# Summing squares on VectorE, and another spread of filler panels, in an eight-core decoder layer

**Profile.** The page is one execution under the profiler, slowest core; times in us unless marked ns, Lnnn a source line. Parts: engine busy times, 40 slices in busy tenths (PEclk is TensorE's granted clock), DMA queues, the critical chain, the costliest instruction groups (busy, mean ns, idle before and its releaser), DMA issues.

```text
span 995.4 us, 11632 instructions; the slowest of 8 cores (983.9 to 995.4 us)
## 1 busy us (share of the span) xinstructions
PE 872.0 (88%) x4403; PEld 513.4 (52%) x4403; DVE 628.0 (63%) x738; ACT 486.1 (49%) x593; POOL 52.9 (5%) x55
## 2 busy tenths in 40 slices
PE   1966788999999888988969899999999999989985
PEld 0422455888888633434435454545555545545553
DVE  0144324676756674243569787878888888878785
ACT  1212113512221374235266476767666776766664
POOL 1200000000000202000015200000000000000000
PEclk9978887999999987997979999999999999999998
DMA  8899999987898895897799999999999999999994
GB/s 274 285 311 327 311 310 316 289 296 277 282 296 286 270 308 153 262 346 268 254 327 330 323 340 323 343 328 341 332 332 332 328 338 326 341 321 343 320 334 152
DMA packets 86450, 302.96 MB, mean 304 GB/s; under 512 B 9922, under 2 KB 12255, under 8 KB 86190
## 3 DMA queue, kind: packets, MB, share of 16 engines
q1 hardware_dynamic: 84650, 297.41, 90.2%
q0 software_dynamic: 1456, 4.57, 2.0%
q10 hardware_dynamic: 288, 0.23, 0.1%
HBM read 300.31 MB, written 1.93 MB: 304 GB/s over the span
## 4 chain that ended last, share of the span: by engine, by line
PE 56%; DMA 26%; DVE 7%; ACT 6%; issue 3%; POOL 1%; SPq 1%; ACTq 0%; DVEq 0%
DMA RW<-in_weights 26%; PE PB L1325 15%; PE PB L1326 13%; PE PB L1327 13%; PE PB L1250 5%; ACT WH L617 3%; DVE WL L890 2%; PE PB L1335 2%; PE PB L1288 1%; DVE AD L911 1%; PE PB L1524 1%; PE PB L1377 1%; PE PB L1385 1%; PE PB L1371 1%; DVE WX L890 1%
## 5 line engine op out<-in xcount | busy, mean ns | idle before, releaser
L617 ACT ACTIVATE WH<-RW 128x1024 fp32r<-128x1024 f32 (+2 forms) x376 | 384.9, 1031 | 280.9 <-DMA RW<-in_weights 276.4
L890 DVE TENSOR_TENSOR WL<-RW,WH 128x1024 fp32r<-128x1024 f32 (+1 forms) x338 | 414.2, 1237 | 145.7 <-ACT WH L617 141.8
L1325 PE MATMUL PB<-WH,H2H 128*68 128x512 f32 x352 | 143.1, 407 | 11.1 <-DVE WL L890 10.2
L1326 PE MATMUL PB<-WH,H2L 128*68 128x512 f32 x352 | 138.9, 395 | 0.0
L1327 PE MATMUL PB<-WL,H2H 128*68 128x512 f32 x352 | 138.9, 395 | 0.0
L1250 PE MATMUL PB<-RW,CS 128*32 128x512 f32 x640 | 94.3, 673 | 18.2 <-DMA RW<-in_weights 18.2
L1325 PE MATMUL PB<-WH,HH 128*128 128x388 f32 (+1 forms) x272 | 96.9, 356 | 0.0
L1326 PE MATMUL PB<-WH,HL 128*128 128x388 f32 (+1 forms) x272 | 94.2, 346 | 0.0
L1327 PE MATMUL PB<-WX,HH 128*128 128x388 f32 x256 | 88.8, 347 | 0.0
L1325 PEld LDWEIGHTS PB<-WH,H2H 128*68 128x68 f32 x352 | 48.6, 138 | 69.6 <-DVE WL L890 42.8
L1325 PE MATMUL PB<-WH,AH 128*68 128x512 f32 x176 | 71.5, 406 | 9.3 <-DVE WL L890 9.1
(11 more groups left out here) (239 smaller groups left out, 823.7 us busy)
## 6 DMA issues: line engine op xcount, KB each, us to landing
RW<-in_weights SPq DMA_DIRECT2D x520, 512.0 KB, 9.2
RW<-in_weights SPq DMA_DIRECT2D x32, 388.0 KB, 7.9
RW<-in_weights SPq DMA_DIRECT2D x16, 384.0 KB, 5.7
XP<-in_x_t SPq DMA_DIRECT2D x4, 896.0 KB, 14.0
XO<-in_x_own_t SPq DMA_DIRECT2D x1, 664.0 KB, 6.2
G<-in_b_g SPq DMA_DIRECT2D x1, 512.0 KB
SS<-in_gla_state POOLq DMA_DIRECT2D x1, 512.0 KB, 12.3
G<-in_b_g POOLq DMA_DIRECT2D x1, 512.0 KB, 8.3
```

Of the source, the lines that this page charges most:

```text
L617: a.activation(WH[s % HIS][:, 0:w], RW[n % RAW][:, 0:w], ACT.Copy).then_inc(S["w_hi"], 1)
L890: d.tensor_tensor(low(n)[:, 0:w], RW[n % RAW][:, 0:w], WH[s % HIS][:, 0:w].bitcast(F32), ALU.subtract)\
L1325: e.matmul(out, h[:, k, cols], wh, start=first, stop=False)
L1326: e.matmul(out, l[:, k, cols], wh, start=False, stop=False)
```

**Timings so far.**

| | before |
|---|---|
| median of 3 runs | 1000.46 us (998.43 to 1002.99) |
| profiled execution, time / span of its slowest core | 997.2 / 995.4 us |
| spans of the eight cores | 983.9 to 995.4 us |
| PE (TensorE) busy | 872.0 us, 88% |
| DVE (VectorE) busy | 628.0 us, 63% |
| ACT (ScalarE) busy | 486.1 us, 49% |
| POOL (GpSimd) busy | 52.9 us, 5% |
| DMA | 302.96 MB, mean 304 GB/s |
| DMA share in the chain of waits | 26%, all of it weights |

**Task.**

```python
mod = jnp.dot(jax.nn.silu(c), w_ada[l]) + b_ada[l]
sh1, sc1, g1, sh2, sc2, g2 = jnp.split(mod[:, None, :], N_MOD, axis=-1)
h = rmsnorm(x, g_mix[l]) * (1 + sc1) + sh1        # mean of x*x over 2048 features
z = jnp.dot(h, w_in[l])                           # q k v | pool | gla q k v gate
...                                               # attention, pooling, gated linear attention
x = x + g1 * jnp.dot(mix, w_out[l])
h2 = rmsnorm(x, g_ffn[l]) * (1 + sc2) + sh2
gate, up = jnp.split(jnp.dot(h2, w_gu[l]), 2, axis=-1)
x = x + g2 * jnp.dot(jax.nn.silu(gate) * up, w_down[l])
```

**Patch.** The 16 squares are added up by VectorE into SA, in a chain of 15 additions of 128x448; the 16 squares of the core's own rows are added by one reduction; TensorE then multiplies once with the ones, behind panel 5 instead of in 16 parts behind panels 0 to 7, and the norm's root is taken at panel 6 instead of 8. The steps' estimate counts half for the panels gq to gg1. Six fillers instead of two stand apart for the place in front of out0. AHEAD is 5 instead of 4, and splits and filler sums stand at the end of a panel's turn instead of at its start.

```diff
-    work += [(x, steps[n + 1]) for n, x in enumerate(OWN[:N_IN])]
+    work += [(x, steps[n + 1] // 2) for n, x in enumerate(OWN[:N_IN])]
...
-BEFORE_OUT, COVER = 2, 8
+BEFORE_OUT, COVER = 6, 8
...
-RAW, HIS, AHEAD = 9, 6, 4
+RAW, HIS, AHEAD = 9, 6, 5
...
-        _at = max(_at, (_n - 2, 1) if _n <= LAST["wide0"] else (_n - AHEAD, 0))
+        _at = max(_at, (_n - 2, 1) if _n <= LAST["wide0"] else (_n - AHEAD, 1))
...
+    SA = sb("SA", [P, PRIOR + OWN_N])
...
-    NORM_AT = KT // 2
+    SUM_AT, NORM_AT = 5, 6
...
             if k >= 4:
-                g.wait_ge(S["ss_mm"], k - 3)
+                g.wait_ge(S["ss_add"], max(k - 4, 1))
             g.tensor_tensor(SQ[k % 4][:, :], XP[:, k, 0:PRIOR], XP[:, k, 0:PRIOR], ALU.mult).then_inc(S["square_g"], 1)
...
+        for k in range(1, KT):
+            if k > 1:
+                d.wait_ge(S["ss_add"], k - 1)
+            d.wait_ge(S["square_a"], (k + 1) // 2)
+            d.wait_ge(S["square_g"], k // 2 + 1)
+            first = SA[:, 0:PRIOR] if k > 1 else SQ[0][:, :]
+            d.tensor_tensor(SA[:, 0:PRIOR], first, SQ[k % 4][:, :], ALU.add).then_inc(S["ss_add"], 1)
+            if k == 1:
+                d.wait_ge(S["square_own"], 1)
+                d.tensor_reduce(SA[:, PRIOR:PRIOR + OWN_N], SQO[:, :, :].rearrange("p k t -> p t k"), AX_X, ALU.add)\
+                    .then_inc(S["ss_own"], 1)
...
             for x in SPLIT_AT.get((n, 0), ()):
                 lo(x)
-            if n + AHEAD in DVE_PANELS:
-                ada_part(n + AHEAD)
...
             for x in SPLIT_AT.get((n, 1), ()):
                 lo(x)
+            if n + AHEAD in DVE_PANELS:
+                ada_part(n + AHEAD)
...
-        def sum_x(k):
-
-            e.wait_ge(S["square_a" if k % 2 else "square_g"], k // 2 + 1)
-            if k == 0:
-                e.wait_ge(S["square_own"], 1)
-            e.matmul(acc_bank(("ss", 0))[:, 0:PRIOR], cst("ones"), SQ[k % 4][:, :], start=(k == 0), stop=(k == KT - 1))
-            mm = e.matmul(acc_bank(("ss", 1))[:, 0:OWN_N], cst("ones"), SQO[:, k, :], start=(k == 0),
-                          stop=(k == KT - 1))
-            mm.then_inc(S["ss_mm"], 1)
+        def sum_x():
+
+            e.wait_ge(S["ss_add"], KT - 1)
+            e.wait_ge(S["ss_own"], 1)
+            e.matmul(acc_bank(("ss", 0))[:, 0:PRIOR], cst("ones"), SA[:, 0:PRIOR], start=True, stop=True)
+            e.matmul(acc_bank(("ss", 1))[:, 0:OWN_N], cst("ones"), SA[:, PRIOR:PRIOR + OWN_N], start=True, stop=True)\
+                .then_inc(S["ss_mm"], 1)
...
-            if n < NORM_AT:
-                sum_x(2 * n)
-                sum_x(2 * n + 1)
+            if n == SUM_AT:
+                sum_x()
```

More of the change, by code:

```diff
@@ L425, in program @@
         "const_in c_in b_g1_in b_g2_in gate_w_in late_in xtok_in gfin_in cs_zero c_silu ones_made ada_sum hs_zero h_sample fold_made ga_ones used sampled w_hi w_lo w_lo_pool "
-        "square_a square_g square_own ss_mm rstd1 xn mod_added mod_done h_scaled aff_own aff1 h_hi h_lo ada_rows "
+        "square_a square_g square_own ss_add ss_own ss_mm rstd1 xn mod_added mod_done h_scaled aff_own aff1 h_hi h_lo ada_rows "
         "acc_act acc_dve side_mm side_act side_dve "
@@ L536, in _ @@
             if k >= 4:
-                g.wait_ge(S["ss_mm"], k - 3)
+                g.wait_ge(S["ss_add"], max(k - 4, 1))
             g.tensor_tensor(SQ[k % 4][:, :], XP[:, k, 0:PRIOR], XP[:, k, 0:PRIOR], ALU.mult).then_inc(S["square_g"], 1)
-        g.wait_ge(S["ss_mm"], KT)
+        g.wait_ge(S["ss_add"], KT - 1)
         g.memset(GA[:, :], 1.0).then_inc(S["ga_ones"], 1)
@@ L674, in squares @@
                 if k >= 4:
-                    a.wait_ge(S["ss_mm"], k - 3)
+                    a.wait_ge(S["ss_add"], max(k - 4, 1))
                 copy(SQ[k % 4][:, :], XP[:, k, 0:PRIOR], "square_a", ACT.Square)
         def rms1():
-            a.wait_ge(S["ss_mm"], KT)
+            a.wait_ge(S["ss_mm"], 1)
             for t, c in enumerate((slice(0, PRIOR), slice(PRIOR, PRIOR + OWN_N))):
```

**After the run.** Change in run time: -0.36%.

Over eight runs each, the changed kernel takes 996.64 us (median, 994.94 to 998.15) and the kernel before 999.91 us. The medians differ by 3.3 us; the ratio of the two kernels on record is 0.9964, 95% interval 0.9949 to 0.998, which is 3.6 us faster, with 2 to 5 us inside the interval. The profiled execution took 997.57 us.

A forecast was written before the change was run, and what follows sets the result against it. It took the weight stream to bound the stretch after the start, PE to be full in 175 to 355 us, and nothing full in 355 to 510 us. -3 + 4.5 - 7 = -5.5 us from 1000.5 gave 995 us, range 986 to 1004.

The forecast's parts named there:

- The 3.2 us of the transfers: Transfers lost in 30 to 50 us, while TensorE did the sums of squares; moving these to VectorE was to give -3 us.
- The splits a place earlier: AHEAD 5 with splits at the end of a panel's turn, on ScalarE and VectorE: same order, so 0.
- The wide stretch: Among kvu and wide, 13 more fillers were to add 4 to 5 us, the DMA share of 0.87 barely having room.
- The stretch to the end of gg1: In 355 to 510 us, fewer fillers in gq to gg1 were to shorten the chain of waits: -7 us.
- In front of out0: The 14.92 us wait for weights there was to stay mostly, six fillers emptying the ring as quickly as before.
- The way to the other side: Wide stretch fillers each cost their whole 1.6 us, four extra add 6 us before out0: 1006 us; slower had chance 0.19.
- The sum: Whole kernel: -3 + 4.5 - 7 = -5.5 us from 1000.5, so 995 us; chance 0.47 for faster by over 0.5%.
- The fillers' share: Part of the total forecast due to moving fillers, +4.5 among kvu and wide and -7 up to gg1: -2.5 us.

**Why the prediction was right, and where it missed.**

**What made it faster.** The cause is the sum of squares leaving TensorE. Before, TensorE did 16 products of 448 columns and 16 of 83 for it among the first eight panels, about 1 us for each of the 16 features (two records of 579 ns, overlapping, and two of 275), until 44 us. Meanwhile the panels that had landed were used up late, their nine buffers came free late, and the transfers fell to a share of 0.94 and 0.74 in 30 to 40 and 40 to 50 us. VectorE, with 4.5 us of work in its first 50 us, had the time; now that it adds, the share is 0.99 and 1.00 (on one core; median of the eight cores in 30 to 50 us: 0.875 before, 1.00 after). With this part alone the kernel was 3.3 us faster (ratio 0.9967, 0.9944 to 0.9991), the changed kernel 3.6 us (0.9964). With the products done twice, about 16 us more of TensorE's work, the kernel was 14.3 us slower than before, the share in 30 to 50 us down to 0.495. With the sums on VectorE but the norm as late as before it was still 3.0 us faster, so it is not that the norm came earlier.

**The 3.2 us of the transfers.** Forecast -3 us at the start, arriving whole. Measured on TensorE, as median of the eight cores, -2.85 us at the start of the first kvu panel and -2.75 at the last product; with this part alone -2.80 and -5.00. Right, and for the reason given, a weight stream that is full behind the dip and passes the lost time on. The 3.2 us were read on one core; the eight-core median of the share, 0.875 in 30 to 50 us, makes it 2.5 us.

**The splits a place earlier: 0.** Forecast as no change, as the order stays. Right: with this edit alone every engine has the same instructions in the same order.

**The wide stretch** (from the first product of kvu to the end of wide3). The step that failed in size: 13 more fillers (12 in the kernel as built, 68 instead of 56) were to lengthen it by 4 to 5 us, for TensorE's and VectorE's work on them, the DMA share of 0.87 having room, barely, for their transfers. It grew by 12.95 us (+11.75 if each core's own stretch is taken first). The room was not there. The row with 0.87 reached to 355 us, past the end of the stretch (338.6 us on that core); from 168 to 330 us, as median of the eight cores, the share was 0.90 at 287 GB/s before and is 0.98 at 305 GB/s now. The added panels are 12 of 0.524 MB, 6.3 MB. Before, 167 us at 287 GB/s moved 47.9 MB; 54.2 MB at 305 GB/s take 178 us. So by this estimate the transfers alone account for 11 us of the growth. The chain of waits of the changed kernel's core 1 in 166.4 to 345.5 us shows the new wait, DMA RW, which the lines listed for that core before do not have:

```profile
by line: PE PB L1337 21.4%; PE PB L1338 19.5%; PE PB L1339 19.0%; DMA RW<-in_weights 9.0%; PE PB L1262 8.3%; DVE AD L912 8.1%; PE PB L1300 5.0%; issue 3.8%; DVE WX L891 3.0%; PE PB L1272 2.0%; PE PB L1381 1.9%; PE PB L1387 1.1%; ACT RWS L62
```

Over the eight cores, as median, the waits for weights in this chain went from none to 13.9 us, and VectorE's sums of fillers (AD) from 8.7 to 16.7 us, so VectorE's work stands in the chain too. But when 24 of the 68 fillers there were loaded in full and computed on only 16 of their 512 columns, the stretch shrank by only 4.5 us. The forecast's 1.6 us of DMA for a filler is also the rate of 333 GB/s that later stages reach; at 305 GB/s it is 1.7 us.

**The stretch to the end of gg1.** Forecast -7 us, of it 3 us of TensorE's products with fillers (PE L1250), nearly all 4.8 us of VectorE's sums of fillers (AD) and a little of the rest, which add up to 8 rather than 7. Measured -15.90 us. The direction was right, the size less than half. The stretch has 16 fillers fewer, about 1 us each. The chain of waits of core 1, before (338.6 to 495.0 us) and changed (345.5 to 487.1 us):

```profile
by line: DMA RW<-in_weights 9.5%; PE PB L1325 8.8%; PE PB L1250 7.5%; PE PB L1326 7.2%; PE PB L1327 7.0%; issue 5.7%; PE PB L1524 5.4%; ACT WH L617 4.7%; DVE AD L911 3.1%; DVE WL L890 3.1%; PE PB L1377 2.3%; PE PB L1491 2.3%; DVE G L1042 2.
...
by line: DMA RW<-in_weights 16.2%; PE PB L1337 9.2%; PE PB L1339 7.7%; PE PB L1338 7.7%; PE PB L1262 7.0%; PE PB L1534 6.0%; issue 3.2%; PE PB L1495 2.8%; PE PB L1501 2.5%; DVE G L1043 2.3%; ACT WH L618 2.2%; DVE WL L891 2.2%; PE PB L1505 2
```

AD is gone, on all eight cores, as forecast. The fillers' products (L1250, now L1262) fell by 1.8 us instead of 3, from 11.7 to 9.9. What the forecast had left at almost nothing is larger: the splits of weights (WH and WL) fell by 6 us and the time at issue by 4.4 on this core. That this is because fewer panels stand between dependent steps is argued, not shown. Waits for weights remain in it, as the chain of core 1 from 345 to 494 us shows (start, us, what):

```profile
353.30 14.57 DMA RW<-in_weights
373.09 2.00 PE PB L1495 x2
377.85 2.02 PE PB L1495 x2
410.20 4.24 PE PB L1534 x16
417.84 4.24 PE PB L1534 x16
429.32 8.40 DMA RW<-in_weights
488.94 10.61 DMA RW<-in_weights
```

The first, 14.57 us, is new: a wait of 11.8 to 16.3 us for weights starts between 347 and 362 us on all eight cores, and on none before. The likely reason, not tested, is that the wide stretch now uses its panels as they land and leaves no full buffers at its end. The last one answers to the 14.92 us wait in front of out0 of before; it did not go.

**In front of out0.** Forecast: the wait stays mostly. It does, yet with four more fillers this place is 1.65 us longer and the stretch from out0 to the first gate 1.80, which the sum had left out. They pay for themselves: with the sums on VectorE and the estimate halved but only two fillers there, the kernel stood at 0.9998 (0.9983 to 1.0014), the sums' gain lost. The way to the other side that the forecast named, each filler costing its whole 1.6 us in the wide stretch and 6 us more in front of out0, 1006 us in all, came in part: the 12 fillers there cost 1.1 us each, between that and the forecast, but the place in front of out0 grew little and the next stretch gave it all back.

**The sum.** -3 + 4.5 - 7 = -5.5 us was forecast, 995 us; measured -3.6 us, 996.64 us. The highest chance, 0.47, was on faster by over 0.5%; measured is 0.36%, with an interval that just reaches 0.51%. The fillers' share was to be -2.5 us and is +0.1 us by TensorE's ends of the stretches in one execution each (-2.75 at the last product less -2.85 at the start), and -0.3 us by the ratios of the changed kernel and of the one with the sums alone, neither apart from zero: they moved 13 to 16 us between two stretches. Alone on the kernel before they measured 0.9986 (0.9965 to 1.0007). So the forecast's 2.5 us for the fillers are not confirmed; the gain that is shown is that of the sums. Two errors of 8 and 9 us in opposite directions cancelled, so the total came out closer than its parts, and that is luck. What stays open is how much of the wide stretch's 13 us is computing, which the run with the fillers hardly computed only bounds from above, and whether the fillers gain or lose 2 or 3 us in all.

**What to carry to other kernels.**

In a ring-buffered stream that is transfer-bound, work that the consuming engine does between two panels can be free up to a point and is then paid at the end almost one for one: here 14 us less of it gave 3 us back, and 16 us more of it cost 14. Move it to an idle engine, and look for it where the DMA share dips in the first slices. Laying fillers elsewhere moves time between stretches rather than saving it: before counting on spare DMA share, compare the bytes to be added with the spare at the rate which that very stretch reaches. Test the parts of a bundled change alone and together: here one half of the filler change cost about 3 us, and the other half gave it back.

**What the runs showed of the hardware.**

A full DMA share does not mean one rate. On core 1 of the changed kernel:

```profile
168.00:300.00 132.00, 125.70 (x867) 102.40 (x866) 94.32 (x147) 37.88 (x57) 0.00 (x0) 1.00 1.00 307
...
580.00:975.00 395.00, 372.59 (x1546) 204.56 (x1545) 316.55 (x279) 275.29 (x283) 3.83 (x3) 0.98 1.00 332
```

The same share of 1.00 moves 307 GB/s in the wide stretch and 332 later. Of the 108 panels of the wide stretch 40 are 384 or 388 KB instead of 512; whether that is the cause was not tried.

VectorE's additions and GpSimd's squares slow each other. A square takes GpSimd 0.93 us when it runs alone and 1.31 beside the additions; the timelines of GpSimd and then VectorE on core 1 with the sums alone (start, us, engine, what):

```profile
13.71 0.93 POOL L539 TENSOR_TENSOR SQ<-XP 128x448 f32<-128x448 f32 x1 [1.00 <-DMA XP<-in_x_t]
16.20 1.31 POOL L539 TENSOR_TENSOR SQ<-XP 128x448 f32<-128x448 f32 x1 [1.55 <-DVE SA L1190]
18.13 1.31 POOL L539 TENSOR_TENSOR SQ<-XP 128x448 f32<-128x448 f32 x1 [0.62 <-DVE SA L1190]
...
13.12 2.40 DVE L1193 TENSOR_REDUCE SA<-SQO 128x83 f32<-128x1328 f32 x1
15.45 12.24 DVE L1190 TENSOR_TENSOR SA<-SA,SQ 128x448 f32<-128x448 f32 x14
```

The square of 0.93 us ran beside VectorE's reduction, which has one input in SBUF and did not slow it. An addition takes VectorE 0.62 us at best and up to 1.24. The Trainium skill, "GPSIMD Engine Reference", section 1, lists GpSimd's SBUF interfaces as shared with VectorE, with contention when a VectorE instruction has two inputs in SBUF; each of these additions has two, and the trace agrees. It cost nothing here, as the sum was complete over 3 us before TensorE came to it.
